# Latent attention on one core: its head loop written out as one sequence of steps

**Profile.** One profiled execution on the slowest core, in us unless ns is written; L12 is line 12 of the kernel. 1 busy time (PEld: TensorE's weight loads), 2 busy tenths in 40 slices (PEclk: granted clock), 3 DMA queues, 4 the chain that ended last, 5 costly groups with the idle time before them and its releaser, 6 DMA issues. The chain is left out here.

```text
span 4310.4 us, 53302 instructions
## 1 busy us (share of the span) xinstructions
PE 3905.8 (91%) x17828; PEld 3001.5 (70%) x17828; DVE 2334.2 (54%) x4095; ACT 2002.3 (46%) x3260; POOL 842.2 (20%) x411
## 2 busy tenths in 40 slices
PE   4699999969998989897879999999999999999799
PEld 1288888858886863685667767777776767677577
DVE  0633332338776543422656766667766666666244
ACT  0233333337765211334455555655655555565522
POOL 0000000010000000003233333333333333333400
PEclk7899999979999999998889999999999999999999
DMA  9421211177553430215621111111111101110153
GB/s 273 135 83 64 74 64 54 49 143 144 118 118 116 136 96 0 74 44 187 212 67 34 24 27 37 34 37 35 34 36 35 34 15 36 37 33 18 36 167 124
DMA packets 293737, 332.76 MB, mean 77 GB/s; under 512 B 153071, under 2 KB 230959, under 8 KB 284999
## 3 DMA queue, kind: packets, MB, share of 16 engines
q1 hardware_dynamic: 283568, 322.11, 27.0%
q10 hardware_dynamic: 9879, 6.98, 1.1%
HBM read 211.07 MB, written 118.60 MB: 76 GB/s over the span
## 5 line engine op out<-in xcount | busy, mean ns | idle before, releaser
L1733 DVE TENSOR_REDUCE ml_peaks<-ml_aux 128x1 f32<-128x512 f32 x1024 | 697.6, 688 | 319.0 <-PE ml_aux L1510 303.8
L1662 ACT ACTIVATE ml_p_f<-ml_scores 128x1024 f32<-128x1024 f32 (+1 forms) x528 | 534.4, 1012 | 708.8 <-PE ml_scores L1510 700.7
L1490 POOL TENSOR_TENSOR ml_p_lo<-ml_p_f,ml_p_hi 128x1024 fp32r<-128x1024 f32 x256 | 632.9, 2472 | 1107.0 <-ACT ml_p_hi L1663 1096.9
L1663 ACT ACTIVATE ml_p_hi<-ml_scores 128x1024 fp32r<-128x1024 f32 (+1 forms) x528 | 530.7, 1005 | 0.0
L1510 PE MATMUL ml_aux<-ml_k_hi,ml_q_hi 96*128 96x512 f32 (+1 forms) x1056 | 430.4, 410 | 68.6 <-DVE ml_peaks L1729 47.9
L1769 DVE TENSOR_TENSOR ml_p_lo<-ml_p_f,ml_p_hi 128x1024 fp32r<-128x1024 f32 (+1 forms) x272 | 365.5, 1344 | 230.1 <-ACT ml_p_hi L1663 230.1
L1510 PE MATMUL ml_out_ps<-ml_p_hi,ml_v_hi 128*128 128x512 f32 (+1 forms) x1056 | 429.2, 406 | 45.0 <-ACT ml_summed_p L1672 28.7
L1510 PE MATMUL ml_scores<-ml_q_hi,ml_k_hi 97*128 97x512 f32 (+1 forms) x1056 | 429.3, 407 | 35.8 <-DMA ml_q_hi<-ml_peak_rows 20.9
L1510 PE MATMUL ml_scores<-ml_q_lo,ml_k_hi 97*128 97x512 f32 (+1 forms) x1056 | 424.4, 402 | 0.0
L1510 PE MATMUL ml_out_ps<-ml_p_hi,ml_v_lo 128*64 128x512 f32 (+1 forms) x1056 | 422.8, 400 | 0.0
L1510 PE MATMUL ml_out_ps<-ml_p_lo,ml_v_hi 128*128 128x512 f32 (+1 forms) x1056 | 420.7, 398 | 0.0
(11 more groups left out here) (186 smaller groups left out, 6780.8 us busy)
## 6 DMA issues: line engine op xcount, KB each, us to landing
mod_w<-in_ada_w SPq DMA_DIRECT2D x12, 2048.0 KB
o_raw<-mixT SPq DMA_DIRECT2D x36, 512.0 KB, 4.9
pr_w_raw<-in_ev_w SPq DMA_DIRECT2D x6, 2048.0 KB, 7.9
lc_v<-na_v_dram SPq DMA_DIRECT2D x64, 144.0 KB, 5.1
x<-o_x SPq DMA_DIRECT2D x18, 512.0 KB, 3.1
v_heads<-hd_result SPq DMA_DIRECT2D x36, 256.0 KB
ml_q_raw<-q_nope SPq DMA_DIRECT2D x16, 576.0 KB, 5.5
ml_k_raw<-k_nope SPq DMA_DIRECT2D x16, 576.0 KB, 8.4
```

The lines of the kernel that those rows point to most:

```text
L1490: nc.gpsimd.tensor_tensor(p_lo[:, n % 3, 0:w], p_f[:, (s * NU + n) % 2, 0:w], p_hi[:, n % 3, 0:w].bitcast(FP32), ALU.subtract).then_inc(lo ...
L1662: nc.scalar.activation(p_f[:, (s * NU + n) % 2, 0:w], src[:, 0:w], ACT.Exp).then_inc(exp_done, 1)
L1663: nc.scalar.activation(p_hi[:, n % 3, 0:w], src[:, 0:w], ACT.Exp).then_inc(exp_done, 1)
L1733: nc.vector.reduce_max(peaks[:, col:col + 1], src[:], AX.X).then_inc(prep_dve, 1)
```

**Timings so far.**

| | before |
|---|---|
| median of 3 runs | 4315.08 us (4314.19 to 4321.39) |
| the profiled execution | 4312.19 us, span of its trace 4310.4 us |
| TensorE busy | 3905.8 us, 91% of the span |
| VectorE, ScalarE, GpSimd busy | 2334.2, 2002.3, 842.2 us |
| stage of this change | 1960.8 to about 4086 us of the span |
| its heads | 2181.5 to 4071 us |

**Reference program.**

```python
def mla(q_lat, kv_lat, k_rope, q_norm_g, w_qb, kv_norm_g, w_kvb):
    q = (rms_norm(q_lat, q_norm_g) @ w_qb).reshape(b, l, MLA_HEADS, MLA_NOPE + MLA_ROPE)      # 64 + 32
    kv = (rms_norm(kv_lat, kv_norm_g) @ w_kvb).reshape(b, l, MLA_HEADS, MLA_NOPE + MLA_V)     # 64 + 64
    ...
        s = (jnp.einsum('bqhd,bkhd->bhqk', qn_b, k_nope)
             + jnp.einsum('bqhd,bkd->bhqk', qp_b, k_pe)).astype(jnp.float32)
        p = jax.nn.softmax(s, axis=-1).astype(v.dtype)
        return jnp.einsum('bhqk,bkhd->bqhd', p, v)
```

**Change tried.** The tasks' table goes. All engines now run the 16 heads as one sequence of 16 x 33 units without a loop, with constant semaphore values: step 0 of head H + 1 follows step 32 of head H, and PE weighs the last two units of a head between the first scores of the next. The splits' high parts (`HI_STEP`) stand at steps 0 to 4, two a step (V: one a step at 6 to 10); their remainders (`LO_STEP`) at odd steps, 1 to 9, two a step (V: one, at 11 to 19). The maxima begin at step 6, three at an even step and two at an odd one up to step 19, then three a step up to 29 (`PEAK_POINTS`). DVE does a step's maxima after its remainder, splits and joins. Unit 0 is weighed into `ml_aux` instead of `ml_out_ps`. ACT copies the last group at step 1 of the next head and unit 0 at step 2 (`COPY`). Inversions move from steps 11, 20, 2 to 11, 21, 3, joins to 4 steps behind them instead of 3.

The weights are loaded in ten DMAs of 512 columns (256 KB) in the order of use (`PART_ORDER`), two semaphores in turn, each DMA waiting for the one two before it; ACT rounds the first latents before any weight, POOL takes their remainder before its memsets, and PE waits at a tile only for the parts that it needs. SP loads head 1's K, Q and V during the projection (`NEXT_LOAD_TILE`), and after it writes the row of maxima before the key rows of the second buffer.

```diff
@@ mla_stage: tables @@
+    PART_ORDER = [0, 3, 2, 5, 6, 8, 1, 4, 7, 9]
...
-    FIRST, LAST_STEP = 2 + (NS + 2) // 3, NU - 4
-    POINT_TASKS = [[[] for _ in range(4)] for _ in range(NU + LAG)]
-    for i in range(N_TASKS):
-        if i < NS:
-            at = 4 * (2 + i // 3) + 1 + i % 3
-        elif i < N_TASKS - 1:
-            at = 4 * FIRST + (i - NS) * 4 * (LAST_STEP + 1 - FIRST) // (N_TASKS - 1 - NS)
-        else:
-            at = 4 * (LAST_STEP + 1) + 3
-        POINT_TASKS[at // 4][at % 4].append(i)
-    STEP_TASKS = [sum(points, []) for points in POINT_TASKS]
...
+    SPLITS = [t for c in range(NCH) for t in (("k", c), ("q", c))] + [("v", c) for c in range(NCH)]
+    NS, NS_KQ = len(SPLITS), 2 * NCH
+    PEAKS = [("pp", 0, 0)] + [("s", t, c) for t in range(NT_S) for c in range(SEQ_S // CH)]
+    NPK = len(PEAKS)
+    HI_STEP = [i // 2 for i in range(NS_KQ)] + [NS_KQ // 2 + 1 + i for i in range(NCH)]
+    LO_STEP = [1 + i // 2 * 2 for i in range(NS_KQ)] + [NS_KQ + 1 + 2 * i for i in range(NCH)]
+    POINTS = lambda step: (0, 1, 2) if step % 2 == 0 else (2, 3) if step <= LO_STEP[-1] else (1, 2, 3)
+    PEAK_POINTS = [(step, point) for step in range(6, NU) for point in POINTS(step)][:NPK]
+    PEAK_AT = {at: i for i, at in enumerate(PEAK_POINTS)}
+    ROW_STEP = PEAK_POINTS[-1][0] + 1
...
+    COPY = [(LAST[g] + LAG) % NU for g in range(NG)]
+    INVERT = [11, 21, 3]
+    JOIN, GATE = 4, 5
@@ SyncE @@
-            for i in range(5):
-                sp.dma_start(w_raw[:, i * D:(i + 1) * D], a["mla_w_heads"][:, i * D:(i + 1) * D]).then_inc(w_in, 16)
+            for i, x in enumerate(PART_ORDER):
+                if i >= 2:
+                    sp.wait_ge(w_in[i % 2], 16 * (i // 2))
+                sp.dma_start(raw_part[:, i * CH:(i + 1) * CH], a["mla_w_heads"][:, x * CH:(x + 1) * CH]).then_inc(w_in[i % 2], 16)
...
+                if e == NEXT_LOAD_TILE:
+                    load_kq(1)
+                    load_v(1)
...
-            load_ahead(0, 1)
-            rows(0, 0)
-            head(0, 0, None, "all")
-            with sp.Fori(0, PAIRS - 2) as j:
-                head(j, 1, (j, 0), "all")
-                head(j + 1, 0, (j, 1), "all")
-            head(PAIRS - 2, 1, (PAIRS - 2, 0), "all")
-            head(PAIRS - 1, 0, (PAIRS - 2, 1), "last")
-            head(PAIRS - 1, 1, (PAIRS - 1, 0), None)
-            finish(PAIRS - 1, 1, NG - 1)
-            sp.wait_ge(stored, 16 * NG * 2 * PAIRS + STORED0)
+            rows(0)
+            load_key_rows(1)
+            for H in range(HEADS):
+                if H:
+                    finish(H - 1, NG - 1)
+                finish(H, 0)
+                if H + 2 < HEADS:
+                    load_kq(H + 2)
+                finish(H, 1)
+                if H + 2 < HEADS:
+                    load_v(H + 2)
+                if H + 1 < HEADS:
+                    rows(H + 1)
+            finish(HEADS - 1, NG - 1)
@@ GpSimd @@
+            lower_latents(0)
             constants(0)
-            lower_latents(0)
...
+            def lower(u):
+                n = u % NU
+                w = CH if n == 0 else QW
+                pool.wait_ge(exp_done, 2 * u + 2)
+                wait_weighed(pool, u - 3)
+                nc.gpsimd.tensor_tensor(p_lo[:, u % 3, 0:w], p_f[:, u % 2, 0:w], p_hi[:, u % 3, 0:w].bitcast(FP32),
+                                        ALU.subtract).then_inc(lo_pool, 1)
+                pool.wait_ge(lo_pool, pool_until(u))
@@ TensorE @@
+            def peak(H, i):
+                kind, t, c = PEAKS[i]
+                s, dst = H % 2, aux[i % 2]
+                if i == 0:
+                    pe.wait_ge(hi_done, H * NS + NS_KQ)
+                    if H:
+                        pe.wait_ge(copied, (H - 1) * NG + 1)
+                if i >= 2:
+                    pe.wait_ge(peak_done, H * NPK + i - 1)
...
-            def head(j, s, prepared):
-                H = j * 2 + s
-                pe.wait_ge(row_in[s], j * 32 + 32)
-                for step in range(NU + LAG):
-                    for point in range(4):
-                        if point < 2 and step < NU:
-                            score(H, s, step, point)
-                        if point >= 2 and step >= LAG:
-                            weigh(H, s, step - LAG, point - 2)
-                        for i in POINT_TASKS[step][point] if prepared else []:
-                            task(H + 1, 1 - s, i)
...
+            for H in range(HEADS):
+                for step in range(NU):
+                    u = H * NU + step
+                    for point in range(4):
+                        if point < 2:
+                            score(u, point)
+                        elif u >= LAG:
+                            weigh(u - LAG, point - 2)
+                        if H + 1 < HEADS and (step, point) in PEAK_AT:
+                            if H == 0 and PEAK_AT[step, point] == 0:
+                                pe.wait_ge(const_done, 8)
+                                pe.wait_ge(kr_in[1], 32)
+                            peak(H + 1, PEAK_AT[step, point])
+                        if H + 1 < HEADS and (step, point) == (ROW_STEP, 3):
+                            peak_row(H + 1)
+            for u in range(HEADS * NU - LAG, HEADS * NU):
+                for half in range(2):
+                    weigh(u, half)
@@ ScalarE @@
+            def raise_(u):
+                w = CH if u % NU == 0 else QW
+                src = scores[u % 2]
+                act.wait_ge(scores_done, u + 1)
+                wait_weighed(act, u - 3)
+                wait_lo(act, u - 2)
+                nc.scalar.activation(p_f[:, u % 2, 0:w], src[:, 0:w], ACT.Exp).then_inc(exp_done, 1)
+                nc.scalar.activation(p_hi[:, u % 3, 0:w], src[:, 0:w], ACT.Exp).then_inc(exp_done, 1)
+            def copy(H, g):
+                i = H * NG + g
+                src = aux[0] if g == 0 else out_ps
+                before = i - (3 if g == 0 else 1 if g == 2 else 2)
+                if before >= 0:
+                    act.wait_ge(out_done, before + 1)
+                act.wait_ge(pv_done, H * NU + LAST[g] + 1)
+                nc.scalar.activation(osum(g)[:, 0:WIDTH[g]], src[:, 0:WIDTH[g]], ACT.Copy).then_inc(copied, 1)
...
             round_latents(0)
+            for i, x in enumerate(PART_ORDER):
+                act.wait_ge(w_in[i % 2], 16 * (i // 2 + 1))
+                nc.scalar.activation(w_hi[:, x * CH:(x + 1) * CH], raw_part[:, i * CH:(i + 1) * CH], ACT.Copy).then_inc(w_hi_done, 1)
...
+            for H in range(HEADS):
+                for step in range(NU):
+                    raise_(H * NU + step)
+                    for g in range(NG):
+                        if step == COPY[g] and (g < NG - 1 or H):
+                            copy(H - (g == NG - 1), g)
+                    for i in HI_AT[step] if H + 1 < HEADS else []:
+                        split(H + 1, i)
+            copy(HEADS - 1, NG - 1)
@@ VectorE @@
+            for H in range(HEADS):
+                for step in range(NU):
+                    u = H * NU + step - 1
+                    if u >= 0 and not BY_POOL[u % NU]:
+                        lower(u)
+                    if H + 1 < HEADS:
+                        for i in LO_AT[step]:
+                            split(H + 1, i)
+                    for g in range(NG):
+                        for after, part in ((0, invert), (JOIN, join)):
+                            if step == INVERT[g] + after and (g < NG - 1 or H):
+                                part(H - (g == NG - 1), g)
+                    if H + 1 < HEADS:
+                        for point in range(4):
+                            if (step, point) in PEAK_AT:
+                                peak(H + 1, PEAK_AT[step, point])
+                        if step == ROW_STEP:
+                            peak_row(H + 1)
+            lower(HEADS * NU - 1)
+            invert(HEADS - 1, NG - 1)
+            join(HEADS - 1, NG - 1)
```

453 lines of the change are left out of this document (179 added, 274 removed).

**After the run.** The kernel now needs 4.7% less time.

The changed kernel took 4115.98 us (median of 4 runs, 4115.38 to 4117.9), the kernel before on the same chip 4318.24 (4314.19 to 4328.44). The ratio is 0.953, with an interval of 0.951 to 0.955. The forecast was 4118. The profiled executions, 4312.19 and 4116.39 us, lie 195.8 apart, where 197 were forecast. The mechanism held in the heads. At the start and the end of the projection the sum held; the end gave more than its part and, as far as the spread lets one tell, the start less.

What follows compares the result with a forecast made beforehand. TensorE was taken to bound the heads, 222.8 us above its own pace through waits and lowered clock. Savings of 178.4 + 10.7 + 8 = 197 us from 4312.2 gave 4115, with 2.9 for the median 4118 us; range 4080 to 4180.

Steps and rivals of the forecast that it cites:

- The turn of a head: Between heads: unit 0's own bank and overlapped weighings remove the copy wait (2.06 us in the row) and the branch (2.38).
- The first maximum: Early in a head: VectorE reaches it after six splits; only a 1.0 us wait at unit 3 remains, clock stays 1.00.
- rival (c): In the heads: the clock still falls once a head, 6 us each, 90 in all, time 4208; chance 0.10.
- The join at step 7: VectorE's remainder, two splits and 1.2 us join delay the first maximum of step 7: TensorE waits 0.8 us a head.
- Rival (b): In the heads: VectorE and GpSimd block each other, one collision a head costs 35 us: 4153, up to 4180; chance 0.17.
- The sum of a head: Remaining waits and slow matmuls total 2.8 us a head, 44.4 us against 222.8 before: 178.4 us saved.
- End of the projection: Before the first head: the row of maxima no longer queues behind six large loads, 10.7 us saved, bounds 6 to 11.
- Start of the projection: Tile 7, gated by ScalarE's rounding of all ten weight parts, starts at 1980.7 instead of 1989.04: 8 us saved.
- (d): Straight code makes TensorE run dry on instruction fetch, over five 2.4 us refills a head; slower, 4325 with six; chance 0.04.
- (e): No change within 0.2% (9 us): five such refills a head, or an unseen wait of 13 us; chance 0.03.

Runs made afterwards that it cites:

- e3: Changed kernel with unit 0 weighed into `ml_out_ps` again, so unit 1 waits for ScalarE's copy; 4115.68 us, ratio 0.951.
- e6: Changed kernel with a drained turn: all weighings of the old head before the first score of the new one; 4157.41 us, ratio 0.961.
- e11: Changed kernel with only the maxima back at their old even places from step 7, splits at their new ones; 4168.87 us, ratio 0.964.
- e2: Changed kernel with both splits and maxima back at their old places; 4197.15 us, ratio 0.970.
- e7: Changed kernel with one or two useless VectorE reductions ahead of each head's first maximum; first score to end 1971.0 and 2027.3 us, against 1949.9.
- e8: Changed kernel with unit 3's remainder on VectorE instead of GpSimd; 4109.63 us, ratio 0.9496.
- e1: Kernel before the change with its hardware loop over heads written out and nothing else changed; 4278.19 us, ratio 0.988.
- e5: Changed kernel with the row of maxima behind head 1's loads, none of them during the projection; 219.3 us to the first score, against 206.2.
- e10: Changed kernel with the old projection start: five large weight DMAs, latents behind them, constants ahead of lower latents; 213.3 us to the first score, against 206.2.
- e4: Changed kernel with the weights in five large DMAs, latents still first; 4117.24 us in one run, 206.1 us to the first score.

**Why the prediction was right, step by step.**

**The turn of a head.** Both waits went, as forecast. e3 shows that the bank of unit 0 gives nothing net: without it 0.72 us is waited on the copy, and 0.95 less at unit 3. Overlapping the heads is what counts (41.7 us, e6). The prediction gave the credit to both.

**The first maximum.** The walk through ACT gave a wait of 1.0 us on GpSimd at unit 3; it is 0.95. For the first maximum it gave the credit to having six splits ahead of it instead of fifteen and a join. e11 shows that with the splits early and the maxima evenly placed the wait is still 2.30: the start in step 6, ahead of step 7's bundle, was needed too. The clock stayed at 1.00 in the heads, so rival (c) is out; e2 and e7 show what it would have needed.

**The join at step 7.** Forecast 0.8, measured 0.46. The join took 1.21 us, as the 1.2 taken, so GpSimd did not block it. Rival (b) is out: the mean of GpSimd's remainders is 2.40 us, that of Q's splits 0.68. The blocking that it feared belonged to the old places.

**The sum of a head.** Forecast 2.8 us above the pace, measured 2.6; 178.4 us saved, measured 179.0 from the first score to the end of the span. Within the 2.6 the errors cancel in part: waits of 0.95 and 0.46 stand for 1.0 and 0.8, the 0.3 on the copy between the halves of a head did not come (0.2 us once in all heads), and what remains is 1.2, where 0.7 was put down for slow matmuls and jitters. The two waits are not additive, as e8 shows: both come from ACT's lateness in the first steps, one through GpSimd and one through VectorE, and removing the first lets PE arrive earlier at the second. Undone one at a time, the places cost 80.8 us (e2) and the turn 41.7 (e6), and the loop costs 32.3 in the kernel before (e1); that is 154.8 of the 179.0, and no run divides the other 24.

**End of the projection.** 10.7 forecast, 13.2 measured (last projection matmul to first score: 21.3 us before, 8.2 after; e5 gives it back). The mis-sized term is "PE starts the same 3.46 us behind": it is 1.89, 1.6 of the 2.5 us. With six loads ahead it was 3.46 before and 2.50 in e5. The other 0.9: the row's second DMA started 6.3 us behind the last projection matmul, where the forecast had 7.2 (2167.4 less 2160.20).

**Start of the projection.** The forecast of the gate, tile 7 at 1980.7, hit to 0.01 us, and that is in part luck: the stage was entered 1.8 us later than before, so that from the entry the tile came 10.1 us earlier. Small DMAs landed in 2.9 us (median), as the 3.0 taken, but the ten parts took 15.4 us where the sum had 17. The term "8 us saved" took tile 7 for the gate of all that follows. Of the 10.1, 8.4 are left at the tenth matmul from there (the clock of 0.50 behind the wait of 3.51), and 5.7 at the first score (7.1 by e10). Against 8 this is less, but by no more than the spread of 4 us. What the runs do show is that it comes from the order of the latents and constants (e10) and, within that spread, not from the small DMAs (e4), from which the prediction reckoned the gate. With 5.7 + 13.2 = 18.9 against 8 + 10.7 = 18.7 the two errors cancelled, which is luck.

**Rivals (d) and (e).** No refill of instructions shows in the heads after: not one wait on "issue". e1, straight code alone, is 1.2% faster than the loop.

**What to carry to other kernels.**

Where engines work through fixed queues, the wait on an item is made by what stands ahead of it in the slowest queue. Place the item that another engine needs soonest ahead of the bundle; moving the bundle alone may not do. Before pricing the removal of one short wait, look whether the next wait is on the same late engine: then it is the same microsecond, and it is only saved once. Trace a late engine back to what it waits for itself: here VectorE was late because ScalarE was. Gains at the start of a stage count only as far as its next limit (here the rounding of all ten parts ahead of the first free bank), so measure them where the stage ends.

**What the runs showed of the hardware.**

The longer the wait of TensorE, the more often the granted clock fell behind it in the heads. Behind waits of 0.95 (after) and 1.31 us (e7) it never did. Behind 0.95 that followed 0.49 within 3 us (e6) it fell in 3 of 15 heads; behind 1.84 (e1) and 2.06 (before) on unit 0's copy in 3 of 14 and 2 of 8; behind 2.30 (e11) in 8 of 14; behind 2.65 (e2) in 14 of 14, and behind 3.51 (e7) in all. In e11 the heads with a fall are 1.6 us longer than those without. What decides in which heads it falls stays open.

The slow stretch was mostly short, also in the kernel before, where the earlier trace rows shows a long one. Two windows of PE there, each over 16 us around the first maximum:

```profile
2801.00:2817.00 16.00, 12.11 (x45) 0.89 0.10 22
2920.00:2936.00 16.00, 15.07 (x45) 0.68 0.09 21
```

At a clock of either 1.00 or 0.50, a mean of 0.89 is 3.5 us of 0.50, and 0.68 is 10. Before, 11 heads have the long one there, behind waits of 2.61 to 3.92 us, and 3 heads the short one, behind 3.76; in e2, e7 and e11 it is 3 to 4 us, in a few heads about 7. Why it was longer before stays open. Before, the clock also fell in 8 heads near their start, in five of them behind the wait on "issue" at the turn. The prediction put all slow clock down to the first maximum, so part of what it booked there belongs to the turn.
